# Hybrid encoder trunk on 8 cores: v, output projection and norm steps moved to other places of the step table

### What is the reference?

```python
xn = rms_norm(x, norm_mix)
u, g, q, k, v = split(xn @ w_in)                 # 512 columns each, D_MODEL = 1024
uc = causal_conv(u)                              # width 4
h = rg_lru(uc)                                   # gates from 8 blocks 64x64, then a linear scan
y_lru = gelu(g) * h
y_att = attend(q, k, v)                          # 8 heads of 64, own chunk of 64 + 8 chunks to the left, bias
mix = concat(rms_norm(y_lru), rms_norm(y_att)) @ w_out
x = x + mix
xn = rms_norm(x, norm_ffn)
x = x + (silu(xn @ w_gate) * (xn @ w_up)) @ w_down      # D_FF = 2816
y = rms_norm(x, norm_final)
```

### What does the change do?

For prompt tiles, eight places in the table change. The v step of block b goes from slot 34+b to 33+2b. The first sum of squares of the LRU output (`ssl` 0) goes from slot 33 to 31. The two output projections of block b go from slots 42+4b and 43+4b to 43+4b and 45+4b, and the second norm (`sq2`, `xs2`, `t2`) two slots on. The sample tile keeps its table. No instruction is added or taken away; the order on every engine changes, and with it which of the three banks a step takes. Ahead of the attention round of a slot stand its v and output projection, as before; this ordering begins with slot 34, so the v step in slot 33 keeps its place in the list, ahead of the gate step `ga` 3.

```diff
@@ plan_of
     for b in range(T["nb"]):
-        put(34 + b if prompt else 24, "v", b)
+        put(33 + 2 * b if prompt else 24, "v", b)
@@
-        put(l + (33 if prompt else 31, 39)[pr], "ssl", pr)
+        put(l + (31, 39)[pr], "ssl", pr)
@@
         put(s, "sca", b)
         put(s + 1, "yab", b)
         put(s + 2, "tA", b)
-        put(s + 3, "o", b, 0)
-        put(s + 4 if prompt else s + 3, "o", b, 1)
-        put(s + 5, "sq2", b)
-        put(s + 7, "xs2", b)
-        put(s + 8, "t2", b)
+        put(s + 4 if prompt else s + 3, "o", b, 0)
+        put(s + 6 if prompt else s + 3, "o", b, 1)
+        put(s + 7 if prompt else s + 5, "sq2", b)
+        put(s + 9 if prompt else s + 7, "xs2", b)
+        put(s + 10 if prompt else s + 8, "t2", b)
```

### What did one profiled run look like?

The page is one execution under the profiler, slowest core; times in us unless marked ns, Lnnn a source line. Parts: engine busy times, 40 slices in busy tenths (PEclk is TensorE's granted clock), DMA queues, the critical chain, the costliest instruction groups (busy, mean ns, idle before and its releaser), DMA issues.

```text
span 3336.1 us, 58668 instructions; the slowest of 8 cores (3321.1 to 3336.1 us)
## 1 busy us (share of the span) xinstructions
PE 3099.3 (93%) x18298; PEld 1532.7 (46%) x18298; DVE 1615.6 (48%) x2422; ACT 1464.2 (44%) x2671; POOL 853.0 (26%) x1467
## 2 busy tenths in 40 slices
PE   4269999999999999999999999999999999999984
PEld 1134545444444545444454545445454544445442
DVE  3236354544646455544646455553645455453432
ACT  3226345263625536263534526263534626363331
POOL 4233123141223213141222213131322313132121
PEclk8689999999999999999999999999999999999995
DMA  9999964555556364554546364555646365454946
GB/s 141 137 155 192 188 205 126 185 183 169 168 158 196 118 213 135 169 190 152 190 150 201 118 206 149 168 177 155 197 143 206 126 190 167 158 183 124 272 148 216
DMA packets 199192, 569.44 MB, mean 171 GB/s; under 512 B 23592, under 2 KB 62064, under 8 KB 198896
## 3 DMA queue, kind: packets, MB, share of 16 engines
q1 hardware_dynamic: 124928, 436.84, 43.8%
q0 software_dynamic: 72656, 128.03, 15.8%
q10 hardware_dynamic: 1312, 0.81, 0.1%
HBM read 549.29 MB, written 68.24 MB: 185 GB/s over the span
## 4 chain that ended last, share of the span: by engine, by line
PE 86%; DMA 4%; another core or an unknown queue 3%; issue 2%; DVE 1%; ACT 1%; POOL 1%; SPq 0%; DVEq 0%; ACTq 0%; POOLq 0%
PE psF L611 36%; PE psF L627 17%; PE psM L645 12%; PE psM L764 7%; PE psM L657 4%; PE psM L695 3%; DMA fw<-wsc 2%; PE psM L594 2%; PE psO L723 2%; PE psM L699 1%; DMA wsc<-w_in 1%; PE psM L666 1%; DVE X L1144 1%; DMA mw<-wsc 1%
## 5 line engine op out<-in xcount | busy, mean ns | idle before, releaser
L611 PE MATMUL psF<-ffnT,fw 128*128 128x512 bf16 (+1 forms) x5984 | 1318.5, 371 | 25.8 <-DMA fw<-wsc 20.0
L611 PEld LDWEIGHTS psF<-ffnT,fw 128*128 128x128 bf16 x5984 | 563.2, 99 | 651.0 <-issue 35.3
L627 PE MATMUL psF<-fw,hT 128*128 128x512 bf16 (+1 forms) x2860 | 662.1, 383 | 14.8 <-DMA fw<-wsc 13.8
L645 PE MATMUL psM<-actT,mw 128*128 128x512 bf16 (+1 forms) x2176 | 499.2, 374 | 23.6 <-DMA mw<-wsc 19.8
L627 PEld LDWEIGHTS psF<-fw,hT 128*128 128x128 bf16 (+1 forms) x2860 | 277.2, 99 | 327.9 <-issue 30.4
L807 ACT ACTIVATE scr<-psF 128x512 f32<-128x512 f32 (+1 forms) x374 | 214.0, 572 | 439.7 <-PE psF L611 437.9
L1013 DVE SCALAR_TENSOR_TENSOR hT<-scr,psF 128x512 bf16<-128x512 f32 (+1 forms) x374 | 246.9, 660 | 242.7 <-PE psF L611 208.5
L1009 DVE SCALAR_TENSOR_TENSOR scr<-scr,psF 128x512 f32<-128x512 f32 (+1 forms) x374 | 244.8, 654 | 213.1 <-ACT scr L807 212.9
L645 PEld LDWEIGHTS psM<-actT,mw 128*128 128x128 bf16 x2176 | 207.9, 99 | 278.5 <-issue 40.9
L926 ACT ACTIVATE pT<-psM 128x512 bf16<-128x512 f32 x464 | 252.5, 595 | 158.9 <-PE psM L699 129.7
L1208 POOL TENSOR_SCALAR st<-st 128x1 f32<-128x1 f32 (+1 forms) x195 | 52.0, 267 | 891.7 <-ACT xsb L815 336.9
(11 more groups left out here) (151 smaller groups left out, 3278.1 us busy)
## 6 DMA issues: line engine op xcount, KB each, us to landing
fw<-wsc SPq DMA_DIRECT2D x544, 512.0 KB, 5.2
mw<-wsc SPq DMA_DIRECT2D x248, 512.0 KB, 5.3
y_prompt<-X POOLq DMA_DIRECT2D x64, 512.0 KB, 7.1
tmp<-x_prompt POOLq DMA_DIRECT2D x56, 512.0 KB, 6.2
X<-x_prompt POOLq DMA_DIRECT2D x56, 512.0 KB, 5.4
fw<-wsc SPq DMA_DIRECT2D x34, 256.0 KB, 6.2
wsc<-w_in POOLq DMA_DIRECT2D x12, 512.0 KB, 62.0
wsc<-w_gate POOLq DMA_DIRECT2D x11, 512.0 KB, 53.8
```

The lines of the kernel that those rows point to most:

```text
L611: i = pe.matmul(psF[t][:, TS], lhsT=wv[:, f % 2, k, :], rhs=ffnT[:, k, TS], start=(k == 0), stop=(k == 7))
L627: i = pe.matmul(psF[t][0:nr, :], lhsT=hT[:, kf, b * 128:b * 128 + nr], rhs=wv[:, kf % 4, :], start=(kf == 0), stop=(kf == NF - 1))
L645: i = pe.matmul(psM[t][:, TS], lhsT=wv[:, m % 2, k, :], rhs=actT[:, k, TS], start=(k == 0), stop=(k == 7))
```

### How long did it take before?

| | before |
|---|---|
| time, median of 3 runs | 3335.93 us (3332.09 to 3343.75) |
| the profiled execution: time, span of the slowest core | 3337.59 us, 3336.1 us |
| TensorE (PE) busy | 3099.3 us, 93% of the span |
| PE busy from 500 to 3000 us | 2469.60 us of 2500, granted clock 1.00 |
| VectorE, ScalarE, GpSimd busy | 1615.6, 1464.2, 853.0 us |
| share of the chain that ended last | PE 86%, DMA 4%, other core 3% |
| L695 scores, L657 v rows, L764 output projection (two groups) | 192.8, 156.7, 135.9 and 135.5 us busy |

### What was predicted before the run?

TensorE, busy 2469.60 of 2500 us at full clock, was taken to bound the full passes. Bank waits saved, 20.1 us, less 3 and 1 us gave 16 us: from 3335.9 to 3320 us, range 3311 to 3330.

### Faster or slower?

The edit cost 1.7% of the run time.

| | before | after |
|---|---|---|
| median time | 3340.97 us | 3397.58 us |
| ratio | 1 | 1.0168, 95% interval 1.0155 to 1.0182 |
| profiled execution, slowest core | 3336.1 us | 3391.0 us |
| PE busy / PE idle in that span | 3099.3 / 236.8 us | 3118.8 / 272.2 us |

The change made the kernel slower by 1.7%, about 56 us; the forecast was 0.5% faster. Of the 54.9 us between the two profiled spans, 35.4 us are idle time of TensorE, and 19.5 us are the same 18298 matmuls taking longer. In some executions the cores of one die show a lower granted clock than those of the other; ratios leave such executions out, and median core spans, taken over the dies, leave out that die alone.

The account below looks back on a forecast made before the run.

Parts of the forecast that it names:

- The earlier sum costs nothing, as its input is ready.: First sum of squares, slot 31: input ready soon after 1652.2 us, TensorE there only at 1656 us, so no cost.
- A wait costs its length: Full passes: TensorE's bank waits were added up by length alone, 20.1 us saved against 3 us of new ones.
- Moving v to slots of two scores saves its 9.3 us of bank waits.: Score matmuls behind v rows: bank waits of 6.1 us (last tile of a sequence) and 3.2 us (others) should nearly all go.
- Moving the output projections saves 10.8 us, a few us of new waits in crowded slots.: Third scores' 10.8 us wait for the residual add should nearly all go; new waits 0.2 us on 14 passes, 3 us.
- crowded slots: Slot 49, now taking five banks, and others the later second norm crowds: 0.2 us of new waits per pass, 3 us.
- The first pass loses 1 us.: First pass: last gates behind v put 3 us on ScalarE, mostly swallowed by the 7.3 us output weights' wait; 1 us.
- The strongest way to the other side: First pass longer by three delays of 5 to 8 us, crowded slots waiting 0.5 us: 3343 us; no separate chance given.

### Why was the prediction wrong?

The main cause of the slowdown: the first sum of squares of the LRU output moved from slot 33 to slot 31, and there its PSUM bank is released only behind the convolution of slot 30 in VectorE's in-order queue, while the gates of slot 32 already want it. That move alone made the kernel 1.18% slower (about 40 us); the changed kernel with it undone was 0.25% above the old one, and the changed kernel with one convolution put behind the sum in VectorE's order, nothing else moved, had a median core span of 3329.5 us, where the old kernel had 3329.6 and the changed one 3381.2. A second, smaller cause is the first pass, which the moved v steps made about 10 us longer.

Point by point:

- *The earlier sum costs nothing, as its input is ready.* This is the step that failed. The input was ready: TensorE did not wait ahead of the sum. The step never asked when the result would be read. A matmul into one of three shared banks has two times that count, the one at which it can start and the one at which its bank comes free, and the second is set by the place of a 0.15 us read in another engine's queue. The read came 5.7 us after the sum's end in the pass looked at, and the gates waited some 2.3 us in each of 16 passes, 37.3 us in all. In the old kernel the same read came 1.0 us after the sum's end (1663.39 to 1664.36), and the two gate matmuls behind the sum took the two other banks.
- *A wait costs its length*, as the forecast added them up. It cost more. Behind 9 of 15 gaps of the gates on the profiled core (those between 300 and 3100 us) the granted clock fell to its lower level for about 3 us, which cost 1.7 us in the pass that was worked out, so by an estimate from that pass some 15 us for the nine. The matmuls of the whole span took 19.5 us more; idle time and slower matmuls together, 35.4 + 19.5 us, are the 54.9 us between the two profiled spans.
- *Moving v to slots of two scores saves its 9.3 us of bank waits.* The waits went, but the v matmuls had covered the exponentials in the slots they left, above all right behind ScalarE's table loads: the values' waits on them rose from 3.8 to 23.0 us with this move alone. With the sum still in slot 33 beside them the gates also wait for v's copy, 8.4 us. Alone this move made the kernel 0.42% slower (0.22 to 0.62), where 9.3 us less had been forecast for the full passes; most of that loss lies in the first pass, though (two points below).
- *Moving the output projections saves 10.8 us, a few us of new waits in crowded slots.* Right in its first half. The waits on the residual add went from 10.8 us to none. The 3 us of new waits did not come in the crowded slots, where small waits of the second norm's transposes even went; waits of the feed-forward's down projection rose instead, from 0.9 to 4.5 us. Alone the move gave a ratio of 0.9983 (0.9958 to 1.0008), a gain not clear of zero.
- *The first pass loses 1 us.* This term was mis-sized. By the medians of the eight cores of the profiled executions the first feed-forward matmul starts at 226.2 us, where it was 215.9, 10.3 us later; from the first v matmul to it, it takes 74.8 us instead of 65.6. With v alone moved it starts at 228.7, with the sum alone moved at 219.3, with the output projections alone moved at 215.4, so most of this comes from v. The forecast saw a wait of 7.3 us for the output weights that would swallow a delay ahead of it. But these weights are sent for only when the last v matmuls have freed the buffer, so the wait moved along: the chain of work that ended last runs from those matmuls through the transfer, issued at 176.12 us, to the first output projection at 190.73.
- *The strongest way to the other side* was put at 3343 us, by the first pass (5 to 8 us from each of three sources, the later release of the v weights' buffer among them) and by crowded slots. The first pass did take about 10 us; the other 40 and more came from the sum, which stood at nothing in the forecast, and the crowded slots brought none.

The parts, each moved alone, by median core spans against before (3329.1 or 3329.6 us): sum +40.7, v +15.6, output projections -8.4 us, together +47.9; all at once +52. The remaining 4 us were not taken apart.

### What carries over to other kernels?

When a step is moved earlier in a static table, check two things for each engine that shares it: that its inputs are ready, and where its reader stands in the reader's own in-order queue, for the reader's place sets when the bank comes free. With few banks in turn, count the takes until the same bank comes round and see what lies in the reader's queue until then. And before matmuls are moved out of a slot to save a bank wait, ask whose latency they cover there: 1.7 us of v rows hid a table load and an exponential. Where they are the last to read a buffer, ask also what is waiting to be sent into it: v two slots later made the first pass 10 us longer.

### What did the runs show of the hardware?

TensorE was busy for hundreds of microseconds at full clock, and in 9 of 15 cases a single gap, these nine of 2.25 to 2.98 us, was followed by a fall to the lower of the two levels (1.2 of 2.4 GHz): the window just behind one showed 0.50, and 8 matmuls that take 1.89 us as the timeline counts them took 2.65 to 3.49 us. The clock came back within about 3 us. Gaps of much the same length did not always do it (the 6 others, 1.96 to 2.58 us, did not; 2.44 us at 2846.92 was followed by 1.89 us). The kernel before, whose waits between 500 and 3000 us are at most 0.9 us, shows 1.00 in all windows of 100 us there, on all eight cores. The Trainium skill, page "TensorE: Matmul & The Clock Gate", section "A second HAM failure mode: psum-queue depth-cycling", tells of a kernel in which short idles between groups of matmuls, with results cycling through the PSUM banks, make the clock swing between the two levels. The rows here agree with that in kind, though with one gap in a pass and not frequent ones: also here a bank not yet free was the reason of the gap.
